# PSUM banks for the transposes of the memory keys, and for the key and value products, in a decoder-trunk step

**Profiler page.** One profiled execution on the slowest core, in us unless ns is written; L12 is line 12 of the kernel. 1 busy time (PEld: TensorE's weight loads), 2 busy tenths in 40 slices (PEclk: granted clock), 3 DMA queues, 4 the chain that ended last, 5 costly groups with the idle time before them and its releaser, 6 DMA issues.

```text
span 975.7 us, 13458 instructions
## 1 busy us (share of the span) xinstructions
PE 905.2 (93%) x4674; PEld 732.0 (75%) x4674; DVE 456.3 (47%) x582; ACT 356.0 (36%) x522; POOL 241.1 (25%) x245
## 2 busy tenths in 40 slices
PE   6899999999999999989899999984699998999994
PEld 5778888888888868546788888873587877888873
DVE  5667212212221123422332222346958798877884
ACT  6665022102211113322322221445246576465552
POOL 0012000000000100000010000220334587788784
PEclk9989999999999999999999999996799999999998
DMA  9995101110110996552000003494368879776722
GB/s 366 419 314 194 49 27 65 65 65 1 65 65 22 368 412 244 238 204 76 1 1 1 1 27 138 189 345 135 94 207 335 334 281 341 258 296 227 271 62 86
DMA packets 44043, 168.09 MB, mean 172 GB/s; under 512 B 12138, under 2 KB 16618, under 8 KB 33593
## 3 DMA queue, kind: packets, MB, share of 16 engines
q1 hardware_dynamic: 27456, 135.08, 36.9%
q0 software_dynamic: 15216, 27.33, 8.3%
q10 hardware_dynamic: 1296, 4.72, 1.2%
HBM read 150.28 MB, written 44.71 MB: 200 GB/s over the span
## 4 chain that ended last, share of the span: by engine, by line
PE 67%; DMA 12%; DVE 7%; issue 6%; POOL 4%; ACT 2%; DVEq 1%; ACTq 0%; POOLq 0%; SPq 0%
PE ps L1642 12%; PE ps L1643 11%; PE ps L1644 11%; PE ps L573 5%; PE ps L575 5%; PE ps L574 5%; DMA acc_rows<-x,idxr 5%; PE ps L1057 3%; DMA t_ring<-in_vc 2%; DMA f_rg_raw<-in_w_xv 2%; DMA x<-acc_rows,idx 2%; PE ps L601 1%; ACT Wh L1810 1%; DVE Wl L1867 1%; POOL xg L1728 1%
## 5 line engine op out<-in xcount | busy, mean ns | idle before, releaser
L1867 DVE TENSOR_TENSOR Wl<-raw,Wh x45 | 102.8, 2294 | 39.6 <-ACT Wh L1810 39.6
L1810 ACT CAST Wh<-raw x45 | 85.5, 1911 | 14.0 <-issue 12.7
L1642 PE MATMUL ps<-Wh,e_xTh 128*128 (+1 forms) x216 | 87.5, 405 | 1.1 <-DVE e_xTl L1872 1.1
L573 PE MATMUL ps<-f_win_h,f_hTh 128*128 128x512 f32 x216 | 85.8, 397 | 0.1
L1643 PE MATMUL ps<-Wl,e_xTh 128*128 (+1 forms) x216 | 85.0, 394 | 0.0
L1644 PE MATMUL ps<-Wh,e_xTl 128*128 (+1 forms) x216 | 84.9, 393 | 0.0
L575 PE MATMUL ps<-f_win_l,f_hTh 128*128 128x512 f32 x216 | 84.3, 390 | 0.0
L574 PE MATMUL ps<-f_win_h,f_hTl 128*128 128x512 f32 x216 | 84.1, 389 | 0.0
L290 POOL TENSOR_SCALAR f_st<-f_st 128x1 f32<-128x1 f32 x20 | 4.0, 202 | 258.5 <-ACT ps L371 212.9
L1728 POOL DMA_INDIRECT xg<-h_rows,idx x28 | 45.3, 1620 | 49.5 <-DVE idx L1587 29.2
L1642 PE MATMUL ps<-f_rg_h,f_cTh 128*128 128x512 f32 x144 | 56.1, 390 | 0.0
(11 more groups left out here) (315 smaller groups left out, 1993.9 us busy)
## 6 DMA issues: line engine op xcount, KB each, us to landing
raw<-in_w_e SPq DMA_DIRECT2D x48, 1024.0 KB, 6.4
t_ring<-in_kc SPq DMA_DIRECT2D x8, 1024.0 KB, 11.4
t_ring<-in_vc SPq DMA_DIRECT2D x8, 1024.0 KB, 8.7
f_win_raw<-in_w_in SPq DMA_DIRECT2D x3, 2048.0 KB, 25.7
f_xT<-in_xT SPq DMA_DIRECT2D x9, 512.0 KB, 4.8
f_xin<-in_x SPq DMA_DIRECT2D x9, 512.0 KB, 3.5
x_rows<-f_xin SPq DMA_DIRECT2D x9, 512.0 KB, 2.9
acc_rows<-x SPq DMA_DIRECT2D x9, 512.0 KB, 5.3
```

Of the source, the lines that this page charges most:

```text
L573: pe.matmul(ps[:, bank, :], hTh[:, c, :], win_h[i][:, c, :], start=(c == 0), stop=False)
L1642: pe.matmul(out, xh, wh, start=(n == 0), stop=False)
L1810: act.copy(Wh[q][:, ds(off, PIECE)], raw[q][:, ds(off, PIECE)]).then_inc(hi_ok[q], 1)
L1867: dve.tensor_tensor(Wl[q][:, ds(off, PIECE)], raw[q][:, ds(off, PIECE)], Wh[q][:, ds(off, PIECE)].bitcast(F32), ALU.subtract).then_inc(lo_ ...
```

**Old kernel.**

| what | value |
| --- | --- |
| time, median of 3 runs | 977.21 us |
| time of the profiled execution | 977.59 us |
| its span, first to last instruction | 975.7 us |
| mean granted TensorE clock | 0.972 |
| busy: TensorE matmul / VectorE / ScalarE / GpSimd | 905.2 / 456.3 / 356.0 / 241.1 us |
| waits of TensorE up to 130 us: for the low parts of slab 0, and for a key copy | 9.3 and 5.1 us |
| 46 to 58 us: TensorE busy, its clock | 7.56 of 12 us, 0.72 |
| 58 to 70 us: TensorE busy, its clock | 12.00 of 12 us, 1.00 |

**Reference program.**

```python
mem_n = rmsnorm(mem_prompt, g_mem)                                   # 256 x 1024
mk = (mem_n @ w_xk[l]).reshape(bp, N_MEM, X_HEADS, X_HEAD_DIM)       # memory keys
mv = (mem_n @ w_xv[l]).reshape(bp, N_MEM, X_HEADS, X_HEAD_DIM)       # memory values
...
proj = h @ w_in                                                      # the mixing block begins
ua = jax.nn.gelu(proj[..., :2 * WIDTH_A])
```

**Modification.** The second group's keys are turned into banks 4 and 5 (the first group's stay in 0 and 1), VectorE copies each group from its own pair, and the wait for the first copy between the two groups is gone. `KVB` gives slab 0 banks 2 and 3, slab 1 banks 4 and 5, slab 2 banks 6 and 7, slab 3 banks 2 and 3. Ahead of the value transposes (into 6, 7 and 4, 5) TensorE waits for both key copies.

```diff
-KVB = (2, 4, 3, 5, 6, 7, 2, 4)
+KVB = (2, 3, 4, 5, 6, 7, 2, 3)
...
-    turned2 = ps[:, 0:2, :].rearrange("p b (c t) -> p (b c) t", t=P)
...
         lo_slab(3)
         for m in range(MC):
             dve.wait_ge(kT_ps, m + 1)
-            dve.tensor_copy(kT[m][:, :, :], turned2).then_inc(kT_ok, 1)
+            dve.tensor_copy(kT[m][:, :, :], ps[:, 4 * m:4 * m + 2, :].rearrange("p b (c t) -> p (b c) t", t=P)).then_inc(
+                kT_ok, 1)
...
         for m in range(MC):
-            if m:
-                pe.wait_ge(kT_ok, m)
             for c in range(KC):
-                last = pe.transpose(ps[:, c // 4, c % 4 * P:(c % 4 + 1) * P],
+                last = pe.transpose(ps[:, 4 * m + c // 4, c % 4 * P:(c % 4 + 1) * P],
                                     nat[m][c // 4][:, c % 4 * P:(c % 4 + 1) * P], ident[:, :])
             last.then_inc(kT_ps, 1)
         slab(3)
         for m in range(MC):
 
             pe.wait_ge(nat_ok, 7 + m)
+            pe.wait_ge(kT_ok, MC)
             for c in range(KC):
```

**Predicted.** TensorE was taken as the bound, broken by one wait: 5.1 us of wait, 1.0 of slow transposes and 1.1 of slow matmuls, about 7.1, less some 0.3 and another 0.3, giving 970.7 us, range 968.5 to 975.3.

**Effect.** Change in run time: -0.24%.

The changed kernel takes 974.12 us (median of 20 runs, 970.89 to 979.32) against 976.71 us for the kernel before (20 runs, 974.06 to 980.65): a ratio of 0.9976, 95% interval 0.9964 to 0.9987. It is faster by 0.24%, some 2.3 us, where 6.5 us were forecast; the time lies inside the range given (968.5 to 975.3), but less than half of the gain came. The times of single executions of either kernel spread over more than that.

The account below looks back on a forecast made before the run.

Parts of the forecast that it names:

- The removal of the wait: At the second key transposes: TensorE's 5.13 us wait goes; transposes follow at 45.3, value transposes begin near 57.5, not 64.41.
- the terms of the forecast: In the front: 5.1 us of wait, 1.0 of slow transposes, 1.1 of slow matmuls, about 7.1, less some 0.3.
- the new wait for both key copies: Ahead of the value transposes: over by 51.6, before they begin near 57.5.
- What follows may take back 0.3 us: Behind the value transposes: z, ready only 0.5 us before TensorE's next work, may cost another 0.3 us of the gain.
- the last input slab: At the first tile's scaled z: z hangs on this slab, its load issued some 2 us earlier, not 7, with slack.
- the end of the slow stretch behind the old wait: Behind the key wait: 1.0 us won from slow transposes and 1.1 us from slow matmuls.
- its case for a slower kernel: Ahead of the third projection: late load, 8 us wait, some 2 us of halved clock, end at 980; chance of slower 0.04.
- carried the front's gain to the end: Later stages: they start from TensorE's progress, so the front's gain is kept to the end.

Follow-up runs that it names:

- a second trace: The changed kernel run once more with no edit, against the kernel before: 974.82 us, ratio 0.9989 (0.9970 to 1.0009).
- the three traces with the empty key wait: One trace each of the kernel before, it with the new bank list alone (ratio 0.9995), and it with GpSimd's order exchanged (ratio 1.0012).
- all eight traces: Two traces of the changed kernel, one each of the kernel before and five edited kernels: new bank list, GpSimd's order exchanged in either, wait filled in either.

**Why the prediction was wrong.**

**The removal of the wait: right.** The forecast was that the second key transposes follow the first, that the fourth slab runs from 46.3 to 57.2, and that the value transposes start near 57.5 instead of 64.41, some 7 us earlier. They started at 56.95. Measured from where the low parts of the fourth slab (slab 3) begin on VectorE, they came 6.6 us earlier (13.15 instead of 19.79 us); measured from the first key transpose, 7.2 (12.91 instead of 20.13), where the terms of the forecast add up to 7.2. That the new wait for both key copies costs nothing was right as well: the copies are over at 50.7, and the fourth slab keeps TensorE busy until 56.85.

**What follows may take back 0.3 us: wrong, and this is the step that failed.** Behind the value transposes come the first tile's projections, and then its mixing, which needs the scaled z. The forecast had seen that z was ready only just before TensorE needed it (it read 0.5 us from the start of a ScalarE eviction; TensorE's own row, 82.62 against z's end at 82.32, gives 0.3), but took z to hang on the last input slab alone, and allowed 0.3 us. z hung on something else: GpSimd computes the scale of the second tile's x ahead of the scale of the first tile's v, VectorE makes z behind v, and the second tile's x is loaded only when the stores of the turned values have landed, as it goes into the memory that these leave. Those stores were issued 7.4 us earlier, but while the DMA engines were busy without a break, took 10.4 us to land instead of 5.4, and the load of x came only 2.2 us earlier. So TensorE, 7 us ahead, caught up with z and stood still for 4.4 us (3.7 in a second trace). This is the main cause of the measured outcome, and one edit shows it: with GpSimd's order exchanged for the first tile alone, so that v's scale doesn't wait for the second x, the changed kernel took 970.32 us, 0.9936 of the kernel before (0.9912 to 0.9960), where the changed kernel in the same comparison stood at 0.9989 (0.9970 to 1.0009). That is some 6 us, about what was forecast. That the size agrees so well is partly luck: in the trace the second tile's u came 5.8 us earlier than in the kernel before, the attention then added 2.1, and what follows the routing took 1.7 back. The same exchange in the kernel before changed nothing (1.0012, 0.9993 to 1.0030): the dependence was there all the time, with 0.3 us to spare.

**The clock was counted on one side only.** The forecast booked 2.1 us for the end of the slow stretch behind the old wait and none for a slow stretch behind a new one, except in its case for a slower kernel. The new wait brought a longer one: the granted clock was 0.50 from 80 to 88 us, and matmuls came 0.43 us apart until 89.2. From the start of the mixing the same work took 9.5 us instead of 5.3, so 4.2 us more. With the wait left as it was and 40 transposes run in it whose results nobody reads, the clock stayed at 1.00 and the second tile's u came 56.8 us after the start of slab 3's low parts instead of 61.3 and 60.6: some 4.1 us for the clock. Over the whole execution the kernel with the filled wait won nothing clear of noise against the changed one (0.9969 of the kernel before, 0.9949 to 0.9988), so the clock's 4.1 us are shown for the front alone. In the kernel before, 45 such transposes in the key wait brought that u 1.4 us forward. The Trainium skill, page "TensorE: Matmul & The Clock Gate", section "What's actually happening", calls the throttled state the default that activity releases. The traces agree: 0.50 behind the empty wait, 1.00 behind the filled one.

The Trainium skill, page "DMA: Bandwidth & Descriptors", section "Anatomy of one DMA — SWDGE (gpsimd) path", says that a wait on a semaphore is done by the issuing sequencer ahead of the dispatch, not by the DMA engines. SyncE's timeline agrees, for SyncE's own queue: with the issues before it over at 68.84, it issued the load of x only at 71.29, when the stores of the turned values, issued from 59.33 on, had landed.

**The account of the front.** 6.6 us gained at the value transposes, less 4.4 of wait and less 4.2 of halved clock behind it, makes a loss of 2.0; the second tile's u came 2.1 us later, counted from slab 3 (61.3 instead of 59.2). Up to there the changed kernel was the slower one in both its traces.

**What stays open: where the 2.3 us that were measured come from.** Not from the front, by the traces. The forecast carried the front's gain to the end, and up to 420 us that held in every trace: the lead or lag at the second u changed by 0.1 us at most. In the traces the gain comes later: the stretch from the second u to the attention took 359.8 and 360.6 us in the changed kernel, 362.7 in the kernel before, by a shorter wait for sample values and a clock that didn't fall in it. In the first of its two traces the clock also held behind a wait of 3.41 us in the attention, behind which it fell in the other trace and in the kernel before, worth 1.6 us. But the kernel before with transposes in its key wait, which has the old banks and the old wait, had both short forms too (359.4 and 224.3 us). So they aren't shown to be a property of the change, and why the three traces with the empty key wait all had the long form of the first wasn't found. What follows the routing took 285.1 to 285.9 us in the three traces that came there before 687 us, and 282.2 to 284.2 in the five that came later; it looks as if some 2 us of a large lead are lost there, but no run tests that. Executions of one kernel differ by more than the gain too: the kernel before ran from 972.6 to 980.0 us in one comparison, with mean clocks from 0.979 to 0.970. With the list of banks changed alone the kernel took 976.50 us (ratio 0.9995, 0.9978 to 1.0013), so the list isn't the source.

**What to carry to other kernels.**

When a stage moves 7 us forward, every input of the next stage needs 7 us of slack, and a value that is ready only tenths of a microsecond early is the first suspect: follow it back through the fixed order of every engine it passes, down to the DMA and what that DMA waits for, not only to the input that comes to mind. A cheap reduction for the next tile, placed ahead of one that this tile needs, is harmless until the next tile's load is late. Book the clock on both sides: a wait taken away returns the slow stretch behind it, a wait made anew brings one of its own, and it may be longer.

**What the runs showed of the hardware.**

- The slow stretch behind a wait differed a lot. Behind the key wait (5.1, 4.8 and 4.6 us idle) TensorE ran at half speed from 50.4 to 55.0, from 49.8 to 53.7 and from 49.7 to 54.8, with transposes and 512-column matmuls; behind the wait for z (4.4 and 3.7 us idle) from 79.7 to 89.2 and from 79.0 to 88.5, with the mixing's 128- and 64-column matmuls first. That the kind of matmul makes the difference isn't tested.
- Transposes of the identity, whose results nobody reads, kept the clock at 1.00 through waits of 4.5 and 5.1 us. In the kernel before, 45 of them were worth 0.37% (0.21 to 0.52%) of the whole.
- The length of a wait didn't settle what the clock did. At the second wait for the sample values it held in the five traces with 1.14 to 2.33 us idle and fell in the three with 2.49 to 2.65; at a wait of 3.41 us in the attention, the same in all eight traces, it fell in six and held in two.
